# The second tower's attention with its looks in the order plain, first, second

## The chip, the cores and the metric

One Trainium2 chip, one core of it. The metric is the device time of one launch in microseconds (us), as the median of several runs.

## The reference, cut to what matters

Two towers of transformer layers run one after the other; the change touches only the attention of the second tower. There, 512 positions look at 768 keys (256 of a context, 512 of their own) with two kinds of heads:

```python
def diff_attend(q1, q2, k1, k2, v, lam):          # 4 heads, values 128 wide
    p1 = softmax(einsum('bqhd,bkhd->bhqk', q1, k1) * scale)
    p2 = softmax(einsum('bqhd,bkhd->bhqk', q2, k2) * scale)
    p = p1 - lam * p2
    return einsum('bhqk,bkhv->bqhv', p, v)

def gqa_attend(q, k, v):                           # 8 heads, values 64 wide
    s = einsum('bqgrd,bkgd->bgrqk', qg, k) * (d ** -0.5)
    return einsum('bgrqk,bkgd->bqgrd', softmax(s), v)
```

The first kind takes two softmaxes, of which the second is weighted and taken off, before it multiplies with the values; its result is then normalised per head. The second kind takes one. Both feed one output projection.

## The kernel before, in words

Everything is fp32. The queries and keys lie with the head dimension on the partitions, two heads (sides) on 64 partitions each. The work is cut into "looks": one look is one block of 128 queries of two heads at all 768 keys. `pair_plan` (from line 416) writes the list of looks, and all engines walk it by the index d:

- A "first" look (F below) and a "second" look (S) are the two softmaxes of the differential heads: 8 of each, 2 pairs of heads by 4 blocks of queries.
- A "plain" look (P) is one of the other kind: 16 of them.
- The order before is eight groups of F, P, S (d = 0 to 23), then the eight P that are left (d = 24 to 31).
- `mate` of an S is its F. F and S are joined on VectorE: the S look's numbers are scaled and the F look's added (`pair_weigh`). So only P and S looks are transposed and multiplied with the values; these have a number `turn`, an F has none.

What each engine does for a look, in the order in which the engine's queue holds it (each engine works strictly in this order):

- TensorE (PE), at d: scores of look d+1 (`pair_scores`, line 1879; 4 products of 64x128 by 64x384) into banks 0 to 3; then the products with the values of look d-1 (`pair_pv`, line 1949) into bank 7; then 12 transposes of look d (`pair_turn`, line 1917) into banks 4 to 6. The last two are left out for an F. The scores of d+1 wait until both sides of look d went through the exponential, since all looks use the same four banks.
- VectorE (DVE), at d: `pair_weigh` of look d (lines 2682 to 2694: a reciprocal, for S one more tiny product, then one pass over 768 columns; for each side), for a P the low half of the result of look d-2 (`pair_lo`, line 2702), then the reduce over the scores of look d+1 (`pair_max`, line 2674).
- ScalarE (ACT), at d: the high half of the result of look d-2 (`pair_hi`, line 1255), three copies of the transposes of look d-1 out of their banks (`pair_ev`, line 1239), then the two exponentials of look d+1 (`pair_exp`, line 1224).

The exponentials of look d write one of three pairs of buffers (`p_slot`), in turn. The exponential waits until the look three places back is done with its buffers: transposed, or, for an F, added into its mate.

The scores of looks 0 and 1 are issued inside the last tile of the values (line 1900); that tile leaves its result in banks 4 and 5, from which ACT copies it (`last_v`, line 1207). The first transposes wait for this copy, at whatever place they stand in PE's queue (`slot_free(t + 2)`).

At four fixed indices, `SUB_AT` = 16, 19, 26, 28, PE sums squares for the norm of a differential head (line 1963) with a logarithm on ACT (line 1270) ahead of that turn's exponentials, and at `COPY_AT` = 19, 22, 29, 31 the finished head is split into a high part by ACT (line 1289) and a low part by DVE (line 2723), which waits for the high part.

PE's loop over the looks, shortened:

```python
for d in range(n_pairs + 1):
    if d and d + 1 < n_pairs:
        pair_scores(d + 1)
    ...
    if d:
        pair_pv(d - 1, subs)
    if d < n_pairs and d not in SUB_AT:
        pair_turn(d)
```

Of the kernel before, what the change touches and what calls it, by code (L numbers as in the profile page):

```python
# [112 lines left out]
def two_towers(nc, a):  # L113
    ctx = ExitStack()
    with ctx:
# [300 lines left out]
        def pair_plan():  # L416

            looks, plain = [], []
            for c in range(2):
                for x in range(0, NX, P):  # L420
                    looks.append([dict(kind=kind, tile=c, x=x, at=(qk, qk)) for kind, qk in
                                  (("first", c), ("second", 2 + c))])
            for c in range(4):
                for x in range(0, NX, P):
                    plain.append(dict(kind="plain", tile=c, x=x, at=(4 + c, 4)))
            order = []
            for first, second in looks:
                order += [first, plain.pop(0), second]
            order += plain
            turns = plains = 0  # L430
            for d, pr in enumerate(order):
                qt, kt = pr["at"]
                rows = [slice(64 * side, 64 * side + 64) for side in range(2)]
                pr.update(q=[q2[r, qt, pr["x"]:pr["x"] + P] for r in rows], k=[k2[r, kt, :] for r in rows],
                          turn=None, plains=plains, mate=d - 2 if pr["kind"] == "second" else d + 2)
                if pr["kind"] != "first":
                    pr["turn"] = turns
                    turns += 1
                    plains += pr["kind"] == "plain"
            return order  # L440

        plans = [mla_plan(0), mla_plan(1)]
        pairs = pair_plan()
        turned_pairs = [pr for pr in pairs if pr["turn"] is not None]
        n_pairs = len(pairs)
# [2633 lines left out]
```

How the kernel before makes its waits and increments, by code:

```python
            def wait(self, n=None):  # L377
                self.eng.wait_ge(self.s, (self.n if n is None else n) + self.plus)
# [160 lines left out]
        @block.sync  # L540
# [9 lines left out]
            def w_step(n, j):  # L550
                sp.wait_ge(lo_ready, n + 1)
                w_load(n + RAW, j)
# [16 lines left out]
            def m_step(m, shift=0):  # L569
                sp.wait_ge(mod_done, shift + (m + 1 - MOD_GROUP))
                m_load(shift + (m + MOD_RING), m % MOD_RING)
# [22 lines left out]
            sp.dma_start(small_w[:, :], a["small_w"][0]).then_inc(loaded, 16)  # L595
            m0 = MOD_GROUP
            for layer in (0, 1):
                n0 = N_IN[layer]
                for j in range(IN_TILES):
                    w_step(n0 + j, (n0 + j) % 4)
                    if j >= 2:
                        m_steps(m0, MOD_IN[layer] // 8)
                        m0 += MOD_IN[layer] // 8
                sp.wait_ge(tile_done, n0 + IN_TILES)
                if layer:
                    sp.dma_start(res3[:, :, 0:NC_], a["context2"]).then_inc(late["context2"], 16)
# [3 lines left out]
                    w_step(n0 + IN_TILES + j, (n0 + IN_TILES + j) % 4)  # L612
                    if j < 4:
                        m_steps(m0, MOD_OUT[layer] // 4)
                        m0 += MOD_OUT[layer] // 4
                sp.wait_ge(tile_done, n0 + IN_TILES + 1)
                if layer == 0:
                    sp.dma_start(small_w[:, :], a["small_w"][1]).then_inc(late["small_w"], 16)
# [48 lines left out]
            def w_low(n, j, free):  # L668
                pool.wait_ge(hi_ready, n + 1)
                if free:
```

## Time and profile before

| | |
|---|---|
| median of 3 runs | 2860.78 us (2856.76 to 2861.16) |
| the profiled execution, its own time | 2860.61 us |
| its span in the profile | 2858.8 us |
| PE busy | 2755.0 us, 96% |
| DVE, ACT, POOL busy | 1624.5, 1121.6, 1142.0 us |
| attention of the second tower | from 1764.7 to about 1916 us of the span |
| granted TensorE clock, mean | 0.995 of 2.4 GHz |

The profile is of one execution. Busy shares tell which engine the whole span hangs on; what a change of order does is to be read in the timeline of the attention, from the starts of the instructions and from what each waited for. Times in the rows are microseconds from the span's start. A merged row of PE with "x8" or "x24" is that many instructions behind one another; each fp32 product appears as two.

### The profile page before, as it was taken

Reading aid. Unit: us, or ns where it says so; the run is one execution under the profiler, and the core shown is the slowest. Engines: PE = TensorE matmul, PEld = TensorE weight load, DVE = VectorE, ACT = ScalarE, POOL = GpSimd, SP = SyncE. Lnnn points to the kernel's source line nnn. Section 1 sums busy time; section 2 is a strip of 40 time slices with the busy share of each in tenths; the row PEclk is TensorE's granted clock in tenths of the full one; section 3 lists DMA queues with packets and bytes.
Section 4 is the critical chain, followed back from the end, with each engine's and each line's share of the span. In section 5 each row is a group of like instructions: output and inputs, shape, how many; then the busy total and the mean of one; then the engine's idle time right before and its main releaser. Section 6 shows DMA issues by size and latency. Waiting matters only on the chain.

```text
span 2858.8 us, 39710 instructions
## 1 busy us (share of the span) xinstructions
PE 2755.0 (96%) x14728; PEld 2224.8 (78%) x14728; DVE 1624.5 (57%) x2354; ACT 1121.6 (39%) x1850; POOL 1142.0 (40%) x554
## 2 busy tenths in 40 slices
PE   6999899999999999999999999889999999999998
PEld 4755588888888766688888788668888889888887
DVE  4877576555646577478455654766634642533133
ACT  4345533121212436542233523664433444443242
POOL 1399333323232368144444331004444443444443
PEclk9999999999999999999999999999999999999999
DMA  7500043332333320035454211003544532222222
GB/s 288 211 1 1 1 148 112 110 129 107 123 112 118 114 108 1 23 114 200 165 191 155 74 67 38 1 9 104 185 161 141 189 118 89 79 98 96 96 96 81
DMA packets 83498, 303.89 MB, mean 106 GB/s; under 512 B 9120, under 2 KB 12704, under 8 KB 82464
## 3 DMA queue, kind: packets, MB, share of 16 engines
q1 hardware_dynamic: 83072, 298.43, 29.4%
q10 hardware_dynamic: 288, 3.55, 0.3%
q8 instruction: 96, 1.57, 0.2%
q14 instruction: 42, 0.34, 0.0%
HBM read 299.84 MB, written 2.10 MB: 106 GB/s over the span
## 4 chain that ended last, share of the span: by engine, by line
PE 56%; DVE 4%; ACT 2%; issue 2%; POOL 0%; DVEq 0%; ACTq 0%; POOLq 0%
PE psum L2004 16%; PE psum L1812 11%; PE psum L1406 9%; PE psum L2025 8%; PE psum L1424 2%; PE psum L1495 2%; PE psum L1879 1%; PE psum L1671 1%; DVE psum L2165 1%; PE psum L1900 1%; DVE tiny L2674 1%; DVE in_lo L2155 1%; PE psum L1690 0%; PE psum L1917 0%; PE psum L1732 0%
## 5 line engine op out<-in xcount | busy, mean ns | idle before, releaser
L672 POOL TENSOR_TENSOR w_lo<-w_raw,w_hi 128x1024 fp32r<-128x1024 f32 x346 | 865.3, 2501 | 1633.0 <-ACT w_hi L758 1632.9
L758 ACT ACTIVATE w_hi<-w_raw 128x1024 fp32r<-128x1024 f32 x346 | 366.9, 1060 | 1244.7 <-PE psum L1812 556.1
L2251 DVE SCALAR_TENSOR_TENSOR residual<-psum,modulation,residual 128x512 f32<-128x512 f32 (+1 forms) x150 | 99.6, 684 | 342.6 <-PE psum L1812 145.9
L2270 DVE CUSTOM_DVE_ANT_0 mod_w<-mod_w,conditions 128x1024 f32<-128x1024 f32 x176 | 288.4, 1648 | 3.3
L2004 PE MATMUL psum<-in_hi,w_hi 128*128 128x512 f32 x672 | 262.3, 390 | 3.8 <-POOL w_lo L672 3.8
L2004 PE MATMUL psum<-in_lo,w_hi 128*128 128x512 f32 x672 | 262.1, 390 | 0.0
L2004 PE MATMUL psum<-in_hi,w_lo 128*128 128x512 f32 x672 | 262.0, 390 | 0.0
L1812 PE MATMUL psum<-in_hi,w_hi 128*128 128x256 f32 (+1 forms) x720 | 218.6, 358 | 2.2 <-POOL w_lo L672 2.2
L1812 PE MATMUL psum<-in_hi,w_lo 128*128 128x256 f32 (+1 forms) x720 | 219.0, 359 | 0.0
L1812 PE MATMUL psum<-hidden_hi,w_hi 128*128 128x256 f32 (+1 forms) x720 | 218.3, 358 | 0.5 <-DVE hidden_lo L2537 0.2
L1812 PE MATMUL psum<-hidden_hi,w_lo 128*128 128x256 f32 (+1 forms) x720 | 218.4, 358 | 0.0
L1812 PE MATMUL psum<-in_lo,w_hi 128*128 128x256 f32 (+1 forms) x720 | 215.9, 355 | 0.0
L1812 PE MATMUL psum<-hidden_lo,w_hi 128*128 128x256 f32 (+1 forms) x720 | 215.5, 354 | 0.0
L1406 PE MATMUL psum<-in_hi,w_hi 128*128 128x256 f32 (+1 forms) x576 | 191.6, 376 | 3.3 <-ACT mixer_space L879 1.9
L1406 PE MATMUL psum<-in_hi,w_lo 128*128 128x256 f32 (+1 forms) x576 | 184.4, 363 | 0.0
L1406 PE MATMUL psum<-in_lo,w_hi 128*128 128x256 f32 (+1 forms) x576 | 183.3, 361 | 0.0
L2753 DVE SCALAR_TENSOR_TENSOR small_w<-psum,vectors,small_w 128x511 f32<-128x511 f32 x88 | 65.9, 749 | 186.3 <-ACT small_w L1317 186.2
L2571 DVE TENSOR_TENSOR scratch<-psum,scratch 128x256 f32<-128x256 f32 (+1 forms) x96 | 54.8, 598 | 187.5 <-ACT scratch L1097 187.5
L1812 PEld LDWEIGHTS psum<-in_hi,w_hi 128*128 128x128 f32 x720 | 135.8, 189 | 24.5 <-POOL w_lo L672 2.8
L1812 PEld LDWEIGHTS psum<-hidden_hi,w_hi 128*128 128x128 f32 x720 | 135.5, 188 | 24.1 <-DVE hidden_lo L2537 2.5
L1812 PEld LDWEIGHTS psum<-in_lo,w_hi 128*128 128x128 f32 x720 | 136.1, 189 | 20.8
L1812 PEld LDWEIGHTS psum<-hidden_lo,w_hi 128*128 128x128 f32 x720 | 135.7, 189 | 20.4
(322 smaller groups left out, 5935.8 us busy)
## 6 DMA issues: line engine op xcount, KB each, us to landing
w_raw<-stream_dram SPq DMA_DIRECT2D x346, 512.0 KB, 4.1
mod_w<-mods_dram SPq DMA_DIRECT2D x176, 512.0 KB, 3.5
mixer_space<-first_mods_dram SPq DMA_DIRECT2D x12, 512.0 KB, 14.8
small_w<-small_w_dram SPq DMA_DIRECT2D x2, 2048.0 KB, 13.5
in_hi_space<-dft_x_dram SPq DMA_DIRECT2D x2, 2048.0 KB, 8.9
residual<-tokens_dram ACTq DMA_DIRECT2D x1, 3072.0 KB, 10.6
in_lo_space<-first_mods_dram SPq DMA_DIRECT2D x4, 512.0 KB, 16.2
conditions<-conditions_dram SPq DMA_DIRECT2D x2, 1024.0 KB, 11.7
```

The source lines that it names most:

```text
L672: nc.gpsimd.tensor_tensor(wlo[:, (j % 2) * 1024:(j % 2 + 1) * 1024], raw3[:, j, :], whi[:, (j % 2) * 1024:(j % 2 + 1) * 1024].bitcast(F32) ...
L758: nc.scalar.activation(whi[:, (j % 2) * 1024:(j % 2 + 1) * 1024], raw3[:, j, :], ACT.Copy).then_inc(hi_ready, 1)
L1406: mm = pe.matmul(bank(2 * (t % 2) + b, c1=s1 - s0), wt[:, j % 2, k, :], x(k, s0, s1), start=(k == 0 and wt is whi3 and x is rhs_hi), stop= ...
L1424: mm = pe.matmul(bank(b0 + tok // 2, c0=256 * (tok % 2), c1=256 * (tok % 2) + 256), x[:, kk, xs], wt[:, k, :], start=(kk == 0 and q == 0 a ...
L1495: mm = pe.matmul(part_out(t + i, cols, p), wt, x, start=(k, q) == terms[0], stop=(k, q) == terms[-1])
L1812: mm = pe.matmul(bank(2 * (t % 2) + b, c1=s1 - s0), wt[:, n % 2, k, :], x[:, k, s0:s1], start=(k == 0 and q == 0), stop=(k == 7 and q == 2))
L2004: mm = pe.matmul(bank(2 * (t % 2) + 1), wt[:, n % 2, k, :], x[:, k, NC_:T], start=(k == 0 and q == 0), stop=(k == 7 and q == 2))
L2025: mm = pe.matmul(bank(2 * (t % 2) + 1), wt[:, n % 2, block_no % 8, :], x[:, k, :], start=(k == 0 and q == 0), stop=(k == kk - 1 and q == 2))
L2251: last = nc.vector.scalar_tensor_tensor(res3[:, m, s0:s1], bank(2 * (t % 2) + b, c1=s1 - s0), M(block_, chunk, m, 1 - b), res3[:, m, s0:s1 ...
L2270: nc.vector.tensor_tensor_reduce(w_tile, w_tile, cvec[:, 0:D], 1.0, 0.0, ALU.mult, ALU.add, dots[:, q:q + 1]).then_inc(mod_done, 1)
L2571: last = nc.vector.tensor_tensor(x, bank(2 * (t % 2) + b, c1=s1 - s0), x, ALU.mult)
L2753: side = nc.vector.scalar_tensor_tensor(x[:, 1:NX], bank(2 * (t % 2) + 1, c1=NX - 1), vec[:, bass.ds(i * 4 + col, 1)], x[:, 1:NX], ALU.mul ...
```

## The change

In every group of three looks the plain one now comes first, and the first and second looks follow it: P, F, S and not F, P, S. The eight P looks at the end stay. So an S keeps its place d, a P comes one place earlier, an F one later, and the distance between an F and its S (`mate`) goes from two to one. The numbers `turn` of P and S stay what they were. `SUB_AT` and `COPY_AT` are not changed.

```diff
@@ -425,14 +425,14 @@
             order = []
             for first, second in looks:
-                order += [first, plain.pop(0), second]
+                order += [plain.pop(0), first, second]
             order += plain
             turns = plains = 0
             for d, pr in enumerate(order):
                 qt, kt = pr["at"]
                 rows = [slice(64 * side, 64 * side + 64) for side in range(2)]
                 pr.update(q=[q2[r, qt, pr["x"]:pr["x"] + P] for r in rows], k=[k2[r, kt, :] for r in rows],
-                          turn=None, plains=plains, mate=d - 2 if pr["kind"] == "second" else d + 2)
+                          turn=None, plains=plains, mate=d - 1 if pr["kind"] == "second" else d + 1)
```

## Rows read from the trace of the kernel before

**Rows 1.** The page's first part: busy time, share of the span, instructions.
```profile
PE 2755.0 (96%) x14728; PEld 2224.8 (78%) x14728; DVE 1624.5 (57%) x2354; ACT 1121.6 (39%) x1850; POOL 1142.0 (40%) x554
```

**Rows 2.** Chain that ended last, in one group: start, us, what.
```profile
1787.54 1.61 PE psum L1879 x8
1789.15 0.95 DVE tiny L2674
...
1790.92 1.08 ACT small_w L1224 x3
```

**Rows 3.** Timeline of one group: start, us, engine, line, [idle before, releaser].
```profile
1782.89 1.56 PE L1879 MATMUL psum<-mixer_space 64*128 64x384 f32 x8 [1.49 <-ACT rope L1224]
...
1783.70 1.02 DVE L2691 SCALAR_TENSOR_TENSOR rope<-rope,tiny,scratch 128x768 f32<-128x768 f32 x1
1784.63 1.82 DVE L2674 TENSOR_REDUCE tiny<-psum 128x1 f32<-128x768 f32 x2
...
1787.54 1.56 PE L1879 MATMUL psum<-mixer_space 64*128 64x384 f32 x8 [0.17 <-ACT scratch L1224]
...
1789.13 1.82 DVE L2674 TENSOR_REDUCE tiny<-psum 128x1 f32<-128x768 f32 x2 [0.59 <-PE psum L1879]
...
1792.05 1.56 PE L1879 MATMUL psum<-mixer_space 64*128 64x384 f32 x8
...
1796.56 0.92 PE L1879 MATMUL psum<-mixer_space 64*128 64x384 f32 x4 [1.49 <-ACT rope L1224]
```

**Rows 4.** Windows: stretch, us; busy PE, PEld, DVE, ACT, POOL; granted clock; DMA.
```profile
1782.89:1796.57 13.68, 11.94 (x98) 8.70 (x98) 11.31 (x22) 9.09 (x21) 0.00 (x0) 1.00 0.00 1
1855.50:1860.00 4.50, 2.01 (x19) 1.55 (x16) 4.39 (x10) 2.19 (x6) 0.00 (x0) 1.00 0.00 0
1255.50:1258.90 3.40, 3.40 (x10) 2.60 (x10) 3.40 (x3) 0.00 (x0) 1.98 (x1) 0.59 0.00 0
...
2500.40:2503.80 3.40, 3.40 (x17) 2.79 (x16) 2.16 (x3) 0.63 (x1) 0.96 (x1) 1.00 0.77 271
```

**Rows 5.** Timeline of PE behind the last S look (d = 24 and 25).
```profile
1875.42 1.56 PE L1879 MATMUL psum<-mixer_space 64*128 64x384 f32 x8 [1.24 <-ACT scratch L1224]
...
1881.09 1.56 PE L1879 MATMUL psum<-mixer_space 64*128 64x384 f32 x8
1882.58 1.09 PE L1949 MATMUL psum<-in_hi_space,mixer_space 128*64 128x128 f32 x16
...
1884.04 1.53 PE L1917 MATMUL psum<-identity,small_w 128*128 128x128 f32 x12
1885.60 1.56 PE L1879 MATMUL psum<-mixer_space 64*128 64x384 f32 x8
```

**Rows 6.** Timeline at the start of the looks, behind the last value tile.
```profile
1764.70 1.56 PE L1879 MATMUL psum<-mixer_space 64*128 64x384 f32 x8
...
1766.77 1.50 PE L1917 MATMUL psum<-identity,small_w 128*128 128x128 f32 x12 [0.51 <-ACT mixer_space L1207]
```

**Rows 7.** Timeline: the low half of a P look between weighing and reduce.
```profile
1907.81 0.28 DVE L2702 TENSOR_TENSOR in_lo<-psum,in_hi 128x128 fp32r<-128x128 f32 x1
1908.01 1.81 DVE L2674 TENSOR_REDUCE tiny<-psum 128x1 f32<-128x768 f32 x2
```

**Rows 8.** Timeline of the two longest hops: scores, and DVE's wait for a copy.
```profile
1852.57 1.56 PE L1879 MATMUL psum<-mixer_space 64*128 64x384 f32 x8 [1.23 <-ACT rope L1224]
1853.58 0.69 DVE L2723 TENSOR_TENSOR in_lo<-small_w,in_hi 128x512 fp32r<-128x512 f32 x1 [2.76 <-ACT in_hi L1289]
...
1859.74 1.56 PE L1879 MATMUL psum<-mixer_space 64*128 64x384 f32 x8 [1.24 <-ACT scratch L1224]
...
1868.76 1.56 PE L1879 MATMUL psum<-mixer_space 64*128 64x384 f32 x8 [1.49 <-ACT rope L1224]
```

**Rows 9.** Timeline of PE in two other stages: matmuls behind its longest waits.
```profile
1254.22 0.50 PE L1812 MATMUL psum<-in_hi,w_hi 128*128 128x512 f32 x1 [1.87 <-POOL w_lo L672]
...
2499.08 0.47 PE L2004 MATMUL psum<-in_hi,w_hi 128*128 128x512 f32 x1 [1.92 <-POOL w_lo L672]
```

## The prediction

> **What bounds the kernel now.** I read the page first: TensorE (PE) is busy 96% of the span [rows 1], so whatever holds PE up at any place is paid at the end, and the change can pay or save only where it holds PE up. The one place that it touches is the second tower's attention, from the first scores behind the last value tile (1764.70) to about 1916. Next I read the chain of waits there [rows 2]: it goes round one loop: the scores of a look on PE, the reduce on VectorE (DVE), the exponentials on ScalarE (ACT), and then the scores of the next look, since all looks share banks 0 to 3. The timeline gives that loop its length [rows 3]. I call the time from one look's scores to the next look's a hop, and F, P, S the looks first, plain, second.
>
> - Scores at 1787.54, reduce at 1789.13, exponential at 1790.12, next scores at 1792.05: 1.59 + 0.99 + 1.93 = 4.51 us. That is the shortest hop.
> - The hop that begins at 1782.89 takes 4.65: its reduce begins at 1784.63, 1.74 after the scores and not 1.59, because DVE is still in the weighing of the S look, whose second pass started at 1783.70.
> - Group by group: 1782.89 to 1796.56 is 13.67 us for three looks, so 4.65 + 4.51 + 4.51. PE is busy for 11.94 of these 13.68 us [rows 4]. It has only 1.7 us to spare per group, and where in the group the spare time lies is what the order decides.
>
> **PE's work per hop.** PE takes, in each turn of its loop, the scores of the next look, the value products of the last look, the transposes of the present one. The F look has neither products nor transposes. Prices by start to start [rows 5]: scores 1.49 (1881.09 to 1882.58), products of a P 1.46 (1882.58 to 1884.04), transposes 1.56 with the step to the next scores (1884.04 to 1885.60). Products of an S: the whole of scores, S products, transposes takes 1881.09 - 1875.42 = 5.67, so 5.67 - 1.49 - 1.56 = 2.62.
>
> Before, starting at the scores named:
> - scores P, products S: 1.49 + 2.62 = 4.11
> - scores S, transposes P: 3.05
> - scores F, products P, transposes S: 1.49 + 1.46 + 1.56 = 4.51
>
> All three fit in a hop of 4.51 to 4.65. After the change:
> - scores F, products of the last S, transposes P: 5.67
> - scores S, products P: 2.95
> - scores P, transposes S: 3.05
>
> **The sum.** Nothing is added or removed: the same looks, instructions and bytes, no DMA moved. Three places pay.
>
> 1. *The hop with 5.67 us of PE work.* It can't be shorter than 5.67, against 4.51 by the loop: +1.16. The trace of before already holds this very neighbourhood, S behind and two P looks ahead, at 1875.42, and PE ran it without an idle time [rows 5]; so the S look's copies out of the transposes' banks, which the products wait for, are in time. It occurs where an S is followed by a group: seven of eight (the eighth S is followed by plain looks in both orders). 7 x 1.16 = 8.12. Lower bound nothing, if the loop had that time anyway; upper bound 7 x (5.67 - 4.11 + 0.15), if what is now waited for is then late too, 12.0. I take 8.12, as the loop behind the late scores starts from an idle DVE and ACT.
>
> 2. *The start.* Look 0 is now a P, so PE has its twelve transposes in its queue before the scores of look 2. Those transposes need banks 4 to 6, which the last value tile has just filled: the copy that empties them is on ACT at 1765.83 behind the split of a weight tile, and the first transposes in the trace of before start at 1766.77, released by it [rows 6]. Before, scores of look 2 went ahead of them, at 1764.70. Now: 1766.77 + 1.56 = 1768.33, so +3.63, and behind PE's wait stand the scores that DVE and ACT idle for. Lower bound 2.07 (the wait alone), upper 3.63 and a lowered clock, below. I take 3.63.
>
> 3. *The low half of a P look.* DVE does it two looks behind. Before, it came with the weighing of an F, where DVE waits anyway. Now it comes behind the weighing of the S, in front of the reduce that is already late. Its price between a weighing and a reduce: 1907.81 to 1908.01, 0.20 us [rows 7]; the hop from the scores of a P becomes 4.85. Eight groups: 1.60. Bounds: nothing, and 8 x 0.28 = 2.2 by its own duration.
>
> In a full group: 4.85 + 5.67 + 4.51 = 15.03 against 13.67. ACT's place for the copies of a P's transposes moves into the same hop as the S result's copy, but that hop waits for PE and leaves ACT idle: nothing.
>
> The two places with long hops stay as they are. At 1852.57 to 1859.74 (7.17) and 1868.76 to 1875.42 (6.66) DVE waits for a copy of ACT before it weighs [rows 8]; both weighings are of an S look, and S looks keep their numbers in the order. The four sums of squares on PE also keep theirs; behind the first two now stand products of a P (1.46), which fit into hops that are long already: nothing, at most 2 x 0.65.
>
> 3.63 + 8.12 + 1.60 = 13.35. On the profiled execution's own time, 2860.61: 2873.96. The median of the runs shown is 2860.78, 0.17 more, so 2874. Nothing behind the stage can give it back: PE's out projection starts from full weight buffers in both cases.
>
> **Rivals.**
> - *PE's long hop is hidden.* If the 5.67 us were covered and only the start and the low half paid: 3.63 + 1.60 = 5.2, 2866. For it: the loop of scores, reduce and exponentials sets the pace in every group now. Against it: 1875.42, where the same three pieces did set the hop. This case stands within 0.2% of before (5.7 us).
> - *The clock falls again and again.* The start puts an idle time of about 2.07 us into PE, and each group two of about 1.4 to 1.8. In the trace of before an idle time of 1.87 at 1254.22 is followed by a stretch at a granted clock of 0.59 [rows 9], that is partly at the lower of the two levels; 3.40 x (1 - 0.59) = 1.4 us lost. A similar wait near 1982 was followed by the same, a third near 2400 was not. Against it in the groups: between 1855.50 and 1860.00 PE is busy only 2.01 of 4.50 us at clock 1.00 [rows 4]. Once at the start: +1.4, inside the range. In each group and the start: 13.35 + 9 x 1.4 = 26, 2887.
> The Trainium skill ("TensorE: Matmul & The Clock Gate", section on HAM oscillation) says that bursts of matmuls with long waits between them each begin at the lower clock. By that rule the repeated case would be the likely one if the new waits are long enough; the stretch at 1854 to 1860 speaks against it for waits of this size.
> - *Faster: the late weighings come free.* The S look now has its F directly ahead, so if the two waits for ACT's copy (7.17 - 4.65 = 2.52, and 2.01), the two hops lengthened by a logarithm on ACT (0.65 each) and the 0.14 in each of eight groups all went, with PE's hop hidden: -6.9, 2853.7. It decides only if DVE gets the copies before it weighs the S, and both orders have the same sequence there; it also needs the start's wait not to be paid.
>
> **How the numbers follow.** Forecast 0.78 (with one fall of the clock at the start or without); hidden hop 0.10; repeated clock falls 0.07; faster 0.03; unforeseen 0.02, put to the slow side. 0.2% is about what a measurement of this kernel can tell from no change. The range: downward to 2867, just above the hidden case, since the forecast with the start's lower bound and no low half gives 2871, and three runs of before spread 4.4 us; upward to 2880, the forecast with +1.4 for the clock, +1.3 at the sums of squares, +0.6 of the low half and 2.7 of that spread. Faster 0.03, same 0.10, slower 0.87.
>
> **What would show it.** Scores of look 2 about 3.6 us later behind the last value tile, with an idle PE before the first transposes released by the copy at line 1207; in groups 2 to 8 a hop of 5.67 with PE busy throughout, one of 4.85 and one of 4.51; the stage 13 us longer, all else as before. It would be wrong if the hop behind the scores of an F were 4.5, if PE's clock in the stage were below 1.00 in most groups, or if the products of an S were found waiting for ACT's copies.

## The result, and the profile after

The changed kernel takes 2867.78 us (median of 20 runs, 2861.94 to 2880.34), the kernel before beside it 2854.88 (20 runs, 2848.9 to 2862.55). The ratio is 1.0052, with a 95% interval of 1.0042 to 1.0063: slower by half a per cent. The forecast was 2874.0, or +13.4 us; the medians differ by 12.9, and the ratio on 2854.88 is +14.8 (12.0 to 18.0). The forecast of 2874.0 was built on three runs of before with a median of 2860.78; twenty give 2854.88, so the measured 2867.78 lies 6.2 under it.

The two profiled spans, 2858.8 and 2862.6, differ by less, 3.8 us, since the stretch ahead of the stage, which the change does not touch, is 12.0 shorter in the second of them (last section). So I compare the stage alone, from the first matmul of the last value tile to the scores of look 31. The windows view gives, after (us; busy PE, PEld, DVE, ACT, POOL; granted clock; DMA):

```profile
1733.19:1908.01 174.82, 143.13 (x1169) 107.37 (x1168) 118.08 (x219) 106.34 (x227) 4.73 (x2) 0.99 0.02 7
1782.09:1797.13 15.04, 11.79 (x96) 8.66 (x97) 11.30 (x22) 9.21 (x21) 0.00 (x0) 1.00 0.00 0
1755.20:1758.60 3.40, 3.40 (x17) 2.80 (x18) 0.00 (x0) 1.79 (x3) 1.22 (x1) 0.60 0.32 88
```

and the same stretch before:

```profile
1745.20:1905.25 160.05, 142.40 (x1169) 106.36 (x1168) 118.09 (x219) 105.33 (x227) 4.73 (x2) 1.00 0.02 8
```

The stage is 14.77 us longer at the same instruction counts, and all of it but 0.7 us is idle time of PE. A group of three looks takes 15.04 where it took 13.68 [rows 4].

The timeline of PE at the start, after (start, us, engine, line, idle before, releaser), answers to [rows 6]:

```profile
1754.75 2.79 PE L1917 MATMUL psum<-identity,scratch 128*128 128x128 f32 x12 [2.00 <-ACT mixer_space L1207]
1757.47 1.76 PE L1879 MATMUL psum<-mixer_space 64*128 64x384 f32 x8
```

The transposes of look 0 stand ahead of the scores of look 2 and PE waits 2.00 us for the copy at line 1207. The scores come 24.28 us behind the value tile's first matmul, against 19.50 before. The twelve transposes take 2.79 us where they took 1.50 [rows 6]: the stretch above, 1755.20 to 1758.60, has a granted clock of 0.60.

One group after, in the timeline, answers to [rows 3] and [rows 5]:

```profile
1782.09 1.56 PE L1879 MATMUL psum<-mixer_space 64*128 64x384 f32 x8 [1.44 <-ACT scratch L1224]
1783.58 2.05 PE L1949 MATMUL psum<-in_hi_space,mixer_space 128*128 128x128 f32 x16
...
1786.36 1.47 PE L1917 MATMUL psum<-identity,scratch 128*128 128x128 f32 x12
1787.77 1.56 PE L1879 MATMUL psum<-mixer_space 64*128 64x384 f32 x8
...
1789.36 1.82 DVE L2674 TENSOR_REDUCE tiny<-psum 128x1 f32<-128x768 f32 x2 [1.96 <-PE psum L1879]
...
1792.28 1.56 PE L1879 MATMUL psum<-mixer_space 64*128 64x384 f32 x8 [1.49 <-ACT rope L1224]
...
1794.02 0.28 DVE L2702 TENSOR_TENSOR in_lo<-psum,in_hi 128x128 fp32r<-128x128 f32 x1
...
1794.22 1.81 DVE L2674 TENSOR_REDUCE tiny<-psum 128x1 f32<-128x768 f32 x2
```

From 1782.09 to 1787.77 PE has no idle time: scores of the first look, products of the second look before it, transposes of the plain look. DVE waited 1.96 us for the scores behind them. The hop from 1792.28 has the low half (1794.02) in front of the reduce, which starts 1.94 behind the scores; before it was 1.74.

**The ledger of the stage, from the starts of the scores in both traces.**

| | before | after | difference | forecast |
|---|---|---|---|---|
| value tile's start to scores of look 2 | 19.50 | 24.28 | +4.78 | +3.63 |
| look 2 to 3 | 4.51 | 4.72 | +0.21 | 0 |
| seven hops behind looks 4, 7, ... 22 | 4.51 | 5.67 or 5.68 | +8.2 | +8.12 |
| eight hops behind looks 3, 6, ... 24, the low half | 4.65, at two places 7.17 and 6.66 | 4.86, 7.38 and 6.85 | +1.6 | +1.60 |
| everything else | | | 0 | 0 |
| sum | 160.05 | 174.82 | +14.77 | +13.35 |

### The profile page after: what moved, and what is told of

It reads as the page before. It is cut to its first block, busy times and chain, and to the rows that moved or that the text cites. A ratio compares the mean times of both kernels' runs of the same rounds, so it can differ in the third digit from the quotient of the medians.

```text
span 2862.6 us, 39710 instructions
## 1 busy us (share of the span) xinstructions
PE 2746.3 (96%) x14728; PEld 2224.1 (78%) x14728; DVE 1627.6 (57%) x2354; ACT 1122.9 (39%) x1850; POOL 1140.5 (40%) x554
## 4 chain that ended last, share of the span: by engine, by line
PE 57%; DVE 4%; ACT 2%; issue 2%; POOL 0%; DVEq 0%; ACTq 0%; POOLq 0%
PE psum L2004 15%; PE psum L1812 11%; PE psum L1406 9%; PE psum L2025 8%; PE psum L1424 2%; PE psum L1495 2%; PE psum L1879 1%; PE psum L1949 1%; PE psum L1671 1%; PE psum L1917 1%; DVE psum L2165 1%; PE psum L1900 1%; PE psum L1732 1%; PE psum L1718 1%; DVE in_lo L2155 1%
## 5 line engine op out<-in xcount | busy, mean ns | idle before, releaser
L2270 DVE CUSTOM_DVE_ANT_0 mod_w<-mod_w,conditions 128x1024 f32<-128x1024 f32 x176 | 295.1, 1686 | 3.3
L1812 PEld LDWEIGHTS psum<-in_hi,w_hi 128*128 128x128 f32 x720 | 135.6, 189 | 22.0 <-POOL w_lo L672 2.8
L2004 PEld LDWEIGHTS psum<-in_hi,w_hi 128*128 128x128 f32 x672 | 126.5, 188 | 31.7 <-POOL w_lo L672 4.2
L1812 PEld LDWEIGHTS psum<-in_hi,w_lo 128*128 128x128 f32 x720 | 135.7, 189 | 19.4
## 6 DMA issues: line engine op xcount, KB each, us to landing
mixer_space<-first_mods_dram SPq DMA_DIRECT2D x12, 512.0 KB, 14.8
```

The costliest lines, as they stand in the source:

```text
L1812: mm = pe.matmul(bank(2 * (t % 2) + b, c1=s1 - s0), wt[:, n % 2, k, :], x[:, k, s0:s1], start=(k == 0 and q == 0), stop=(k == 7 and q == 2))
L2004: mm = pe.matmul(bank(2 * (t % 2) + 1), wt[:, n % 2, k, :], x[:, k, NC_:T], start=(k == 0 and q == 0), stop=(k == 7 and q == 2))
L2270: nc.vector.tensor_tensor_reduce(w_tile, w_tile, cvec[:, 0:D], 1.0, 0.0, ALU.mult, ALU.add, dots[:, q:q + 1]).then_inc(mod_done, 1)
```

## The experiments

In each the stage is measured in the profile from the value tile's first matmul to the scores of look 31, beside 160.05 before and 174.82 after. The ratios are against runs of the kernel before on the same chip. Each kernel has one profile, and the edits are shown shortened. In the three that change the order, `g` is the number of the group, and `mate` is set to fit. Some expectations name runs by number: e1 and e3 are the first group old and the last four groups new, e6 is the later low half of a head in the old order, e8 both edits of the old order.

### Only the first group in the old order

```diff
-                order += [plain.pop(0), first, second]
+                order += [plain.pop(0), first, second] if g > 0 else [first, plain.pop(0), second]
```

> The first group of looks in the old order (first, plain, second), the other seven in the new one. Counted from the first matmul of the last value tile to the scores of look 31: 160.05 us before, 174.82 after. Theory of three prices (start, hop full of PE work, low half in front of the late reduce): the start's price goes, what stays is 7 x 1.16 + 7 x 0.20 = 9.5, so 169.6, scores of look 2 at 19.5 behind the value tile's start as before; whole kernel 9 to 10 us over before. Rival, that the long hops are a consequence of the late start (the engines out of step for the rest of the stage): hops back to 4.51 and 4.65, stage 160 to 161.

Ratio 1.0044 (1.0031 to 1.0057). Scores of look 2 at 19.50, so the start's price is gone and the seven hops of 5.67 and the low halves stay: the long hops don't come from the late start. The stage is 171.98, 2.4 more than the 169.6 of the sum. The surplus is one hop, that from look 22 to 23: 8.07 and not 5.67.

### Only the first group in the new order

```diff
-                order += [first, plain.pop(0), second]
+                order += [plain.pop(0), first, second] if g == 0 else [first, plain.pop(0), second]
```

> Only the first group in the new order. Three prices: the start alone, 3.63 plus about 1.15 if the clock falls in PE's wait, and one low half 0.20: stage 163.9 or 165.0 against 160.05 before, and no hop of 5.67 before look 24. Rival, that the start is given back later by the wait for the tile's copy being over: stage 160 to 161, kernel as before.

Ratio 1.0020 (1.0010 to 1.0029), stage 165.39. Look 2 at 24.12, look 2 to 3 in 5.02, one hop of 4.86, and every hop from look 4 to 31 within 0.03 of before. Nothing of the start is given back. The clock fell here too: the stretch from 1763.00 to 1768.00 has 0.66. The 0.4 over the 165.0 that I expected with a fall lie in the hop of 5.02.

### Four of eight groups in the new order

```diff
-                order += [first, plain.pop(0), second]
+                order += [plain.pop(0), first, second] if g > 3 else [first, plain.pop(0), second]
```

> Groups 0 to 3 in the old order, 4 to 7 in the new one. Three prices: four hops of 5.67 and four low halves, 4 x 1.36 = 5.4: stage 165.5, hops up to look 12 those of before. Rival, that one late hop is enough and the price does not go with the number of groups: stage nearer 161 or nearer 169.

Ratio 1.0023 (1.0014 to 1.0032), stage 167.66. Up to look 12 the hops are those of before; then 5.68, 5.67, 5.67 and, from look 22, 7.83. Without the surplus of the last the stage is 165.50, the sum exactly: the price goes with the number of groups.

### The low half behind the reduce

```diff
-                if d > 1:
+                if d > 23:
                     pair_lo(d - 2)
                 if d + 1 < n_pairs:
                     pair_max(d + 1)
+                if 1 < d < 24:
+                    pair_lo(d - 2)
```

> The new order, and in the groups (looks up to 23) DVE does the low half of a plain look's result behind the reduce and not in front of it. Three prices: the hop that begins at a plain look's scores goes from 4.85 to 4.65, 8 x 0.20 = 1.6 less than after: stage 173.2 against 174.82. Rival, that the 4.85 comes from ACT (two different copies in that stretch): hop stays 4.85. Second rival: PE's products of the second look then wait for the low half, and the 5.67 hop grows.

Ratio 1.0036 (1.0023 to 1.0050), stage 173.79. All eight hops lose their 0.2: 4.65 or 4.66, and 7.18 and 6.65 at the two long places. So the 0.20 was the low half's place on DVE. The hops behind looks 22 and 25, each behind one of the long ones, took 5.98 and 5.94 in place of 5.67; without these 0.58 the stage is 173.21. The windows show a granted clock of 0.58 from 1869.00 to 1872.00 and of 0.82 from 1884.00 to 1888.00 in that trace, behind PE waits of 2.84 and 2.33 us.

### What follows for a plain look, one look later

Inside the groups each engine issues what follows on a plain look one place later; the order of scores and exponentials stays the new one. `held(d)` is true for the plain looks up to 23. PE's part, shortened (the same for `pair_ev`, `pair_hi` and `pair_lo`):

```diff
+                if d > 1 and held(d - 2):
+                    pair_pv(d - 2, subs)
-                if d:
+                if d and not held(d - 1):
                     pair_pv(d - 1, subs)
-                if d < n_pairs and d not in SUB_AT:
+                if held(d - 1):
+                    pair_turn(d - 1)
+                if d < n_pairs and d not in SUB_AT and not held(d):
                     pair_turn(d)
```

> The new order of scores and exponentials, but in the groups everything that follows for a plain look (transposes and products on PE, the copies on ACT, the low half on DVE) is issued one look later than in the new kernel, which puts each of these back to where it stood beside its neighbours before. Three prices: all three go, hops 4.65, 4.51, 4.51, scores of look 2 at 19.5 behind the value tile's start, stage 160 to 160.5, kernel as before within 0.1%. Rival, that the closeness of the first and second look costs by itself (the second waits for the first's weighing, or the buffers come free later): hops stay over 4.7.

Ratio 1.0001 (0.9983 to 1.0019), stage 160.10. The timeline of PE's scores in this kernel, and one group in its windows:

```profile
1770.10 1.56 PE L1888 MATMUL psum<-mixer_space 64*128 64x384 f32 x8 [1.49 <-ACT rope L1228]
1774.76 1.56 PE L1888 MATMUL psum<-mixer_space 64*128 64x384 f32 x8 [0.17 <-ACT scratch L1228]
1779.27 1.56 PE L1888 MATMUL psum<-mixer_space 64*128 64x384 f32 x8
1783.78 1.56 PE L1888 MATMUL psum<-mixer_space 64*128 64x384 f32 x8 [1.49 <-ACT rope L1228]
```
```profile
1765.59:1779.27 13.68, 11.94 (x96) 8.70 (x97) 11.30 (x22) 9.10 (x21) 0.00 (x0) 1.00 0.01 2
```

4.66, 4.51, 4.51, and the same busy sums as in [rows 4]. Having the first look directly ahead of the second costs nothing that the stage shows (160.10 against 160.05). The whole loss is where the plain look's later work falls.

### The fall of the clock behind look 22

Two runs above had a hop of about 8 us where the sum says 5.67. The windows of this hop in the first-group-old run and in the changed kernel, each in its own trace:

```profile
1864.23:1872.30 8.07, 8.06 (x45) 6.22 (x45) 4.38 (x9) 4.44 (x10) 0.00 (x0) 0.69 0.01 2
```
```profile
1861.12:1866.79 5.67, 5.67 (x44) 4.70 (x44) 4.37 (x9) 4.43 (x10) 0.00 (x0) 1.00 0.01 3
```

PE is busy throughout in both; the granted clock is 0.69 in one and 1.00 in the other. Just before, PE had the same work and the same wait of 2.84 us in both; here from the changed kernel, with the wait in the other long hop, behind look 24, as the last line:

```profile
1858.15 0.33 PE L1917 MATMUL psum<-identity,conditions 128*128 128x128 f32 x1 [2.84 <-DVE rope L2691]
1861.12 1.56 PE L1879 MATMUL psum<-mixer_space 64*128 64x384 f32 x8 [1.44 <-ACT scratch L1224]
...
1875.19 0.33 PE L1917 MATMUL psum<-identity,conditions 128*128 128x128 f32 x1 [2.33 <-DVE rope L2691]
```

The first is the long hop of [rows 8], where DVE waits for ACT's copy of a finished head. In the old order PE has a plain look's products there, and its idle time is 1.25 and 1.24 us. In the new order these products have been done a look earlier, and it is 2.84 and 1.44: both longer in sum and longer in one piece. Behind look 24 it was 0.86 and 1.24 and is 2.33 and 1.44. To test whether the wait brings the fall, the wait for the copy is taken out of the new order:

```diff
-                if d in COPY_AT:
-                    h = COPY_AT.index(d)
+                if d - 1 in COPY_AT:
+                    h = COPY_AT.index(d - 1)
                     dve.wait_ge(s2["mix_hi"], h + 1)
```

> The new order with DVE's low half of a finished head one look later (edit of e6). Two claims. The waits for ACT's copy go, as they did in the old order: 4.2 us less stage, 170.6 with one fall of the clock at the start. And in the new order the hop behind look 21's scores left PE idle for 2.84 us in one piece, where before it was 1.25 and 1.24; with the wait gone the clock should not fall behind look 22's scores (it did in e1 and e3, where that hop took 8.07 and 7.83 in place of 5.67). Rival, that the falls there come from the lower work of PE over the whole stage in the new order: a lowered stretch between looks 21 and 24 all the same.

Ratio 1.0042 (1.0027 to 1.0058), stage 170.32. The hop behind look 21 is 4.86 and the one behind look 22 is 5.67, with no fall of the clock:

```profile
1859.30 0.33 PE L1917 MATMUL psum<-identity,conditions 128*128 128x128 f32 x1 [0.33 <-DVE rope L2691]
1862.27 1.56 PE L1879 MATMUL psum<-mixer_space 64*128 64x384 f32 x8 [1.44 <-ACT scratch L1224]
```

The first claim held: 4.5 us less stage than after. The second is weaker than it looks, since the profile of the changed kernel has the wait and no fall either; one execution without a fall can be chance.

### The first transposes behind the scores of look 2

```diff
+                if d == 1:
+                    pair_turn(0)
                 if d:
                     pair_pv(d - 1, subs)
-                if d < n_pairs and d not in SUB_AT:
+                if 0 < d < n_pairs and d not in SUB_AT:
                     pair_turn(d)
```

> The new order, and PE takes the transposes of look 0 behind the scores of look 2 and not ahead of them. If the start's price is the place in PE's queue, scores of look 2 come at 19.5 behind the value tile's start and not 24.28. ACT then has look 0's copies ahead of look 2's exponentials, which holds these to about 1769 against 1767.3 in before: a hop of about 6.2 from look 2 to 3. Net about 3 us less than after, stage 171.5 to 172.5. Rival, that the copy out of the value tile's banks holds the stage up anyway: stage 174 to 175.

Ratio 1.0046 (1.0030 to 1.0061). Look 2 at 19.50, look 2 to 3 in 6.13: the start's price is the place in PE's queue, and ACT's copies take back 1.6 of it. The stage is 173.96, over the 171.5 to 172.5 expected and close to the rival's 174 to 175, but not for the rival's reason: look 2 came at 19.50, and again it is the hop behind look 22, which took 8.18:

```profile
1853.28 0.33 PE L1917 MATMUL psum<-identity,conditions 128*128 128x128 f32 x1 [2.85 <-DVE rope L2693]
1856.24 2.93 PE L1879 MATMUL psum<-mixer_space 64*128 64x384 f32 x8 [1.44 <-ACT scratch L1224]
```
```profile
1856.24:1864.42 8.18, 8.18 (x45) 6.33 (x45) 4.38 (x9) 4.45 (x10) 0.00 (x0) 0.68 0.00 0
```

Without it the stage would be 171.45.

### What the old order leaves open

Three edits of the kernel before. First, the same later low half of a head as above, in the old order:

> The old order, and DVE makes the low half of a finished head one look later than at the fixed indices (19, 22, 29, 31 become 20, 23, 30, 32). By the rows of before, the hops of 7.17 and 6.66 are DVE waiting for ACT's copy before it weighs a second look: they become 5.3 to 5.5 and 4.65, 3 to 4 us less in all, kernel 0.1% faster. Rival: PE's idle time there is made by something else (the copies of the transposes behind ACT's copy of the head) and the hops stay over 6.

Ratio 0.9983 (0.9966 to 1.0000), stage 155.84. The hops of 7.17 and 6.66 become 4.66 and 4.66, with one of 4.76 behind the first, so 4.2 us less and the first of them shorter than the 5.3 to 5.5 expected. It was DVE's wait, and the rival, hops over 6, is out.

Second, each side of a look's scores waits only for its own exponential:

```diff
-                if d:
-                    pe.wait_ge(sa["exped"], 2 * d)
-                for b in (0, 1):
-                    for side in range(2):
+                for side in range(2):
+                    if d:
+                        pe.wait_ge(sa["exped"], 2 * d - 1 + side)
+                    for b in (0, 1):
```

> The old order, and the scores of a look are issued side by side of the head pair, each side waiting only for its own exponential of the look before. The loop of 4.51 then loses the 0.89 of the second exponential from its chain, until PE (11.94 of 13.68 us busy per group) or DVE (11.31) is the bound: hops of about 4.0, 24 x 0.4 = up to 10 us less, stage 150 to 155. Rival: reduce and exponential of one side are still chained through DVE's order (the reduce stands behind the weighing, which waits for both exponentials), and nothing is gained.

Ratio 0.9990 (0.9973 to 1.0007), stage 158.96 where I expected 150 to 155. The hops of a group are 3.63, 5.29 and 4.61, 13.53 in all against 13.68. The timeline shows who keeps the gain:

```profile
1780.71 2.44 PE L1879 MATMUL psum<-mixer_space 64*128 64x384 f32 x8 [0.60 <-ACT conditions L1224]
...
1782.40 1.02 DVE L2691 SCALAR_TENSOR_TENSOR rope<-rope,tiny,scratch 128x768 f32<-128x768 f32 x1
1783.34 1.82 DVE L2674 TENSOR_REDUCE tiny<-psum 128x1 f32<-128x768 f32 x2
...
1786.00 1.81 PE L1879 MATMUL psum<-mixer_space 64*128 64x384 f32 x8
```

The scores start early at 1780.71, but the reduce at 1783.34 stands behind both weighings of the second look. The rival held, but for the 1.1 us by which the stage is shorter.

Both edits together:

> The old order with both edits of the two runs ahead: if they are independent, the sum of their gains; if the second one's gain is bound by DVE, less than the sum.

Ratio 0.9968 (0.9952 to 0.9983), median 2845.09, stage 154.82: 4.2 of the first and 1.0 of the second. It has the shortest stage and the lowest median of the study.

Third, on top of both, DVE takes the sides in turn:

```diff
-                    pair_weigh(d)
-                if d > 1:
-                    pair_lo(d - 2)
-                if d + 1 < n_pairs:
-                    pair_max(d + 1)
+                    pair_weigh(d, (0,))
+                if d + 1 < n_pairs:
+                    pair_max(d + 1, (0,))
+                if d < n_pairs:
+                    pair_weigh(d, (1,))
```

(with the low half and the reduce of side 1 behind them)

> The old order with both edits of e8, and DVE takes the sides in turn: weighing of side 0, reduce of side 0 of the next look, weighing of side 1, reduce of side 1. In e8 the hops of a group are 3.63, 5.29 and 4.61: two are long because the reduce of the next look stands behind both weighings. If DVE's order is the cause, they shrink towards PE's and DVE's own work (11.9 and 11.3 us per group, so about 4.0 each): stage 154.82 down to 144 to 148. Rival: the long hops are PE's products and transposes, and then they stay: stage 154 to 155.

Ratio 1.0113 (1.0088 to 1.0138), stage 188.64: my expectation failed, and the rival, too. The timeline:

```profile
1783.42 1.57 PE L1879 MATMUL psum<-mixer_space 64*128 64x384 f32 x8
1785.01 0.96 DVE L2674 TENSOR_REDUCE tiny<-psum 128x1 f32<-128x768 f32 x1 [2.95 <-PE psum L1879]
1785.88 0.15 DVE L2682 RECIPROCAL tiny<-tiny 128x1 f32<-128x1 f32 x1
```

The reduce of side 0 waits 2.95 us, and the weighing of side 1 stands behind it. It starts 1.59 us behind the scores, no sooner than when both sides' scores were issued bank by bank, although side 0 is now issued whole and first. The starts of the single matmuls tell why: the two sides, on 64 partitions each, run next to each other. Cut out of the same timeline at 1783.30 to 1783.50:

```profile
1783.42 0.60 PE L1879 MATMUL psum<-mixer_space 64*128 64x384 f32 x2
```

These are the first matmul of side 0 and that of side 1, each behind its own wait for an exponential, and they start 0.01 us apart; so do the last ones of the two sides, at 1784.49 and 1784.50. A side by itself is no faster: in the kernel of the second edit, where side 1 starts 0.88 later (both together take the 2.44 us shown above and not 1.56), side 0's first and last matmul start 1.07 apart, as here. So side 0 gains nothing by being issued first, and the interleaving puts a wait into DVE's queue for nothing.

## Why the prediction was right

**The number.** The forecast that held is the difference, +13.4. That it meets the 12.9 of the medians within half a microsecond is in part luck: the stage grew by 14.77 in the profiles, and single executions of one kernel lie 10 us apart. The absolute 2874 missed by 6.2, because its base, the median of three runs, was 5.9 above that of twenty; 2867.78 is only 0.8 inside the lower end of the range.

**What bounds the stage.** The loop of scores, reduce and exponentials, 4.51 us, set every hop that neither PE's work (5.67), a weighing or low half on DVE (4.65, 4.86), a logarithm on ACT (5.16, 5.32) nor the copy of a head (7.17, 6.66) made longer; it was 4.51 or 4.52 at all such places of before and after.

**The hop of 5.67.** Right in mechanism, place, number and size: seven times 5.67 or 5.68. The neighbourhood at the end of the old order [rows 5] was the same work for the same engines, and it carried over to the hundredth. The run with four groups gave the price in proportion, and the run with the plain look's work put back gave all of it back.

**The start.** The place was right, +3.63 by the sum, and the size was off: 4.78. The missing 1.15, and 0.21 of the next hop, is the lowered clock behind PE's wait of 2.00 us: the transposes took 1.29 more, the scores 0.20. I had priced it, 1.4, and counted it as a side case. It came in each of the profiled kernels with this start that kept it (after, only the first group new, low half behind the reduce, low half of a head later): 24.28, 24.12, 24.29, 24.29. It belonged into the sum: of the three waits of this size that I had looked at in the trace of before, the two of 1.87 and 1.93 had been followed by such a stretch, and the one of 1.92 at 2499.08, which I placed near 2400, had not [rows 4, 9]; in the thirteen profiles of the study that last one was followed eleven times.

**The low half.** Right, 0.20 each; the run with it behind the reduce removed just this.

**Bounds that were not needed.** Behind the sums of squares I allowed 2 x 0.65; the hops there are 5.16 in both. ACT's work cost nothing.

**What I missed.** I wrote that the two long hops stay as they are. Their length does (7.38 is 7.17 and the low half), but PE had the products of a plain look in them before, and without these its idle time has one piece of 2.84 us in the first and of 2.33 in the second. Behind the 2.84 the granted clock fell in four of the five profiled kernels that have it: +2.40, +2.16, +2.51, and +0.31 where the fall came earlier; in the profile of the changed kernel it did not. Behind the 2.33 it fell in one of the same five, the one with the low half behind the reduce: +0.27. The four profiled kernels with the old order's PE work at that place (before, only the first group new, plain one look later, each side for its own) had no fall of the clock there. Taking the wait away took the surplus away in the one execution profiled, which is a hint and no proof. What decides whether a fall comes is open (last section).

The ratio of 1.0052 has the 1.0047 of the sum inside its interval; these falls may be the rest and part of the runs above 2874. The clocks on record fit that: the mean granted clock of the changed kernel's twenty runs is 0.9916, and the four runs from 2877.37 upward all have 0.990; that of before, in the three later series of 23, 35 and 19 runs, is 0.9937 to 0.9939. Where those runs lost it, no trace shows.

**The rivals.** The hidden hop fell: the hops are there. The repeated fall of the clock in every group did not come: 15.04 at clock 1.00 in the window of a group. The Trainium skill ("TensorE: Matmul & The Clock Gate", HAM oscillation) says that bursts of matmuls with long waits between them each begin at the lower clock. The traces agree for the start's wait of 2.00 us, in part for those of 2.84 and 2.33, and not for the waits of 1.4 and 1.5, of which most groups have two (the counts are in the last section). The faster case did not come, as foreseen: DVE's wait for the copy has the same sequence in both orders. These waits were worth 4.2 us, where I had 4.53, but it takes an edit of its own to get them.

## What to carry to other kernels

Where a serial loop through several engines sets the pace and one engine's side work fills the gaps, write that engine's work for each turn of the loop as a row of numbers, for the old and for the new order. A reordering that keeps the sum pays for every turn whose sum goes over the loop's length, and gets nothing for the turns that fall below it. Then look for each engine's first instruction that stands in its queue ahead of something urgent and waits for a stage before: it moves with the order, too. And look at the longest single wait that the new order leaves to the matmul engine: where one grew here from 1.25 to 2.84 us, the clock fell behind it in four profiles of five.

## What the runs showed that I had not expected

**Two speeds of one loop.** The executions of the kernel before fall into two groups some 10 us apart (ten of its first twenty runs from 2848.9 to 2853.0, ten from 2856.8 to 2862.6), and those of most other kernels here do likewise. In the traces it is the matmuls of the first tower's MLP. The groups of instructions between 500 and 860 us, before and then after:

```profile
L1812 PE MATMUL psum<-hidden_hi,w_lo 128*128 128x512 f32 x183 | 73.8, 403 | 0.0
L1812 PE MATMUL psum<-hidden_hi,w_hi 128*128 128x512 f32 x182 | 72.4, 398 | 0.0
L1812 PE MATMUL psum<-hidden_lo,w_hi 128*128 128x512 f32 x182 | 71.9, 395 | 0.0
```
```profile
L1812 PE MATMUL psum<-hidden_hi,w_hi 128*128 128x512 f32 x179 | 70.0, 391 | 0.0
L1812 PE MATMUL psum<-hidden_lo,w_hi 128*128 128x512 f32 x179 | 70.0, 391 | 0.0
L1812 PE MATMUL psum<-hidden_hi,w_lo 128*128 128x512 f32 x179 | 70.0, 391 | 0.0
```

The same code at 395 to 403 ns or at 391, and the granted clock of the stretch is 1.00 in both; of thirteen profiled kernels, six show the one and seven the other, and their value tile comes at 1741.5 to 1745.7 us of the span in the six and at 1730.5 to 1736.8 in the seven. Between about 420 and 930 us the two traces drift apart by 9 of the 12.0 us. What chooses is open. It is why a change worth 13 us is read from the stage and from many runs, and not from two profiles' spans.

**The clock after a wait.** The table has all waits of PE over 1.5 us in the second tower's attention, and the five between 950 and 2600 us in other stages, whose code no edit touched, over the thirteen profiles. "Followed" means that a lowered clock set in between 0.3 us before the wait's end and 1.6 us behind it.

| wait, us | where | followed |
|---|---|---|
| 2.00 | attention, the start, new order | 4 of 4 |
| 2.63 | attention, the start, sides in turn | 1 of 1 |
| 2.84 | attention, behind look 21, new order | 4 of 5 |
| 2.33 | attention, behind look 24, new order | 1 of 5 |
| 2.01 | attention, behind looks 28 to 31, sides in turn | 0 of 4 |
| 1.51 to 1.77 | attention, sides in turn | 0 of 14 |
| 1.87 | other stage, 1254.22 in before | 11 of 13 |
| 1.92 | other stage, 2499.08 in before | 11 of 13 |
| 1.93 | other stage, 1981.22 in before | 4 of 13 |
| 1.53 | other stage, 1619.24 in before | 3 of 13 |
| 1.89 | other stage, 989.39 in before | 1 of 13 |

Waits of 1.4 to 1.5 us, two in most groups of the new order, were followed by none. The length of a wait does not separate the cases: nearly the same wait is followed almost always at one place and almost never at another, and the same wait in the same code goes either way from one execution to the next. What else decides is open.
